# Router of a mixture of experts: the counts of picks as bf16 products, and the gate's rows built earlier in another PSUM bank

## What was changed

The counts become two bf16 products: A01 is written as bf16, the two constant matrices are copied to bf16 during `out2`, and both token tiles are multiplied in one product of 64 columns by each constant. VectorE adds the totals of the first tile itself. The transpose of the gate moves into the seventh tile of `out2`, its copy to ScalarE's part there, the spreading products ahead of the counts, and both go to PSUM bank 5; ScalarE copies the spread gate right after it has scaled the token rows. The zero products and the first half of the residual stay after the counts.

```diff
+        e.tensor_copy(CNT[:, 0, :], TWO[:, B_SLT:B_SLT + 128]).then_inc(s_cb, 1)
+        e.memset(CNT[:, 1, :], 1.0).then_inc(s_cb, 1)
...
             pe_raw_logits(e, (2, 3))
+            e.transpose(PS[5][0:8, 0:128], MOD[:, 2, 40:48, V2], ident).then_inc(s_rtp, 1)
...
+            if j == 7:
+                e.wait_ge(s_rtp, 1)
+                e.wait_ge(s_fd, 2)
+                e.activation(G8T[:, :], PS[5][0:8, 0:128], ACT.Copy).then_inc(s_g2, 1)
...
+        e.wait_ge(s_rtp, 3)
+        e.activation(G2Q[:, :], PS[5][:, 0:256], ACT.Copy).then_inc(s_g2, 1)
         e.wait_ge(s_rtd, at_step["eg"])
         e.activation(EG, EG, ACT.Exp).then_inc(s_rta, 1)
-        e.wait_ge(s_rtp, 2)
-        e.activation(G8T[:, :], PS[7][0:8, 0:128], ACT.Copy).then_inc(s_g2, 1)
         e.wait_ge(s_rtd, at_step["r1"])
         e.activation(R1, R1, ACT.Exp).then_inc(s_rta, 1)
-        e.wait_ge(s_rtp, 3)
-        e.activation(G2Q[:, :], PS[6][:, 0:256], ACT.Copy).then_inc(s_g2, 1)
...
     def pe_router(e):
-        pe_counts(e)
-        e.transpose(PS[7][0:8, 0:128], MOD[:, 2, 40:48, V2], ident).then_inc(s_rtp, 1)
         e.wait_ge(s_g2, 1)
         for j in range(2):
-            last = e.matmul(PS[6][:, 128 * j:128 * j + 128], TWO[0:8, B_PICK + 128 * j:B_PICK + 128 * j + 128], G8T[:, :],
-                            start=True, stop=True)
+            c = 128 * j
+            last = e.matmul(PS[5][:, c:c + 128], TWO[0:8, B_PICK + 128 * j:B_PICK + 128 * j + 128], G8T[:, :], start=True, stop=True)
         last.then_inc(s_rtp, 1)
+        pe_counts(e)
         e.wait_ge(s_zero, 1)
         e.wait_ge(s_rta, 8)
...
-        slt = TWO[:, B_SLT:B_SLT + 128]
+        e.wait_ge(s_cb, 2)
         e.wait_ge(s_rtd, at_step["a01"])
-        e.matmul(PS[4][:, 0:32], slt, A01[:, 0, :], start=True, stop=True)
-        e.matmul(PS[4][:, 32:64], slt, A01[:, 1, :], start=True, stop=False)
-        e.matmul(PS[4][:, 32:64], ONES[:, :], A01[:, 0, :], start=False, stop=True)
-        e.matmul(PS[4][:, 64:96], ONES[:, :], A01[:, 0, :], start=True, stop=False)
-        e.matmul(PS[4][:, 64:96], ONES[:, :], A01[:, 1, :], start=False, stop=True).then_inc(s_cnt, 1)
+        both = A01[:, :, :].rearrange("p a n -> p (a n)")
+        e.matmul(PS[4][:, 0:64], CNT[:, 0, :], both, start=True, stop=True)
+        e.matmul(PS[4][:, 64:128], CNT[:, 1, :], both, start=True, stop=True).then_inc(s_cnt, 1)
...
         e.wait_ge(s_cnt, 1)
-        e.tensor_copy(PC, PS[4][:, 0:96]).then_inc(s_rtd, c.up())
+        e.tensor_copy(TOT, PS[4][:, 64:96]).then_inc(s_rtd, c.up())
+        e.tensor_copy(PC[:, 0:32], PS[4][:, 0:32]).then_inc(s_rtd, c.up())
+        e.wait_ge(s_rtd, c.n - 1)
+        e.tensor_tensor(PC[:, 32:64], PS[4][:, 32:64], TOT, ALU.add).then_inc(s_rtd, c.up())
+        e.tensor_tensor(TOT, PS[4][:, 96:128], TOT, ALU.add).then_inc(s_rtd, c.up())
...
     def pe_first_gather(e):
 
         e.wait_ge(s_rta, 8)
+        e.wait_ge(s_g2, 2)
         e.wait_ge(X0.slot, 4)
```

More of the change, by code:

```diff
@@ L260, in block_program @@
     H2T = at("H2T", [128, 2, 1024], F32, o2)
-    G8T = at("G8T", [8, 128], F32, oG + 8 * KB)
+    G8T = at("G8T", [8, 128], F32, o2 + 22240)
+    CNT = at("CNT", [128, 2, 128], BF16, oZ + 19392)
+    A01 = at("A01", [128, 2, 32], BF16, oZ + 19904)
     G2Q = at("G2Q", [128, 256], F32, oG + 9 * KB)
@@ L315, in block_program @@
     s_mc, s_mn, s_num, s_hq, s_hr, s_hf, s_mt = (sem(n) for n in ("s_mc", "s_mn", "s_num", "s_hq", "s_hr", "s_hf", "s_mt"))
-    s_cnt, s_acc = sem("s_cnt"), sem("s_acc")
+    s_cnt, s_acc, s_cb = sem("s_cnt"), sem("s_acc"), sem("s_cb")
     s_fd, s_fp, s_fq, s_r5, s_root = (sem(n) for n in ("s_fd", "s_fp", "s_fq", "s_r5", "s_root"))
@@ L2445, in block_program @@
     R1, RD, WGT, IDF = small(2), small(2), small(2, 2), small(2, 2)
-    AA, A01, PR, PC = small(4, 32), small(2, 32), small(4, 32), small(96)
+    AA, PR, PC, TOT = small(4, 32), small(4, 32), small(64), small(32)
     PP, S0, S1b, BIG, GS, BLK, POS = (small(4) for _ in range(7))
@@ L2603, in top @@
                 e.max_index(ix[:, a, :].bitcast(U32), mx[:, a, :], src[:, a, :]).then_inc(s_rtd, c.up())
-        e.wait_ge(s_rtp, 1)
+        e.wait_ge(s_rtp, 2)
         e.wait_ge(s_root, 1)
@@ L2637, in dve_router @@
         e.wait_ge(s_rtd, c.n)
-        e.tensor_tensor(A01, A4[:, :, 0, :], A4[:, :, 1, :], ALU.add).then_inc(s_rtd, c.up())
+        e.tensor_tensor(A01[:, :, :], A4[:, :, 0, :], A4[:, :, 1, :], ALU.add).then_inc(s_rtd, c.up())
         at_step["a01"] = c.n
         e.wait_ge(s_cnt, 1)
-        e.tensor_copy(PC, PS[4][:, 0:96]).then_inc(s_rtd, c.up())
+        e.tensor_copy(TOT, PS[4][:, 64:96]).then_inc(s_rtd, c.up())
[3 more added lines that the diff above has]
+        e.tensor_tensor(TOT, PS[4][:, 96:128], TOT, ALU.add).then_inc(s_rtd, c.up())
         e.wait_ge(s_rtd, c.n)
-        e.tensor_scalar(IND, PC[:, 64:96], -16.5, 1.0 / CAP, ALU.add, ALU.mult).then_inc(s_rtd, c.up())
+        e.tensor_scalar(IND, TOT, -16.5, 1.0 / CAP, ALU.add, ALU.mult).then_inc(s_rtd, c.up())
         e.tensor_tensor(PR.rearrange("p (a k) n -> p a k n", a=2), A4,
```

## What the kernel has to compute

```python
def hier_moe(h, w_rg, b_rg, w_re, b_re, w1, w3, w2):
    gp = jax.nn.softmax((h @ w_rg + b_rg).astype(jnp.float32), axis=-1)
    g_w, g_idx = lax.top_k(gp, 1)
    ...
    e_w, e_loc = lax.top_k(ep, TOP_K_EXPERTS)
    weights = g_w * e_w / jnp.sum(e_w, axis=-1, keepdims=True)
    expert_id = g_idx * EXPERTS_PER_GROUP + e_loc
    ...
    counts = jnp.bincount(flat_e, length=N_EXPERTS)
    ...
    dest = pad_start[sorted_e] + (jnp.arange(n_assign) - cnt_start[sorted_e])
    ...
    xs = h[row_tok].reshape(n_blocks, MOE_BLOCK_ROWS, d)
    ...
    return (jax.nn.silu(xb @ w1[e]) * (xb @ w3[e])) @ w2[e]
...
        x = x + g2[:, None, :] * moe      # g2: the gate, one row of 1024, the same for every token
```

## Where the time went without the edit

| what | before |
|---|---|
| time, median of 3 runs (lowest to highest) | 1600.33 us (1599.8 to 1601.4) |
| time of the profiled execution | 1602.65 us |
| its span in the trace | 1600.9 us |
| PE busy | 1393.3 us (87%) |
| DVE busy | 713.4 us (45%) |
| ACT busy | 523.7 us (33%) |
| DMA, mean over the span | 247 GB/s |

### Profiler output for the unedited kernel

One profiled execution on the slowest core, in us unless ns is written; L12 is line 12 of the kernel. 1 busy time (PEld: TensorE's weight loads), 2 busy tenths in 40 slices (PEclk: granted clock), 3 DMA queues, 4 the chain that ended last, 5 costly groups with the idle time before them and its releaser, 6 DMA issues.

```text
span 1600.9 us, 24658 instructions
## 1 busy us (share of the span) xinstructions
PE 1393.3 (87%) x10283; PEld 1047.7 (65%) x10284; DVE 713.4 (45%) x1301; ACT 523.7 (33%) x975; POOL 59.2 (4%) x52
## 2 busy tenths in 40 slices
PE   6999999999999999978999989999896667676565
PEld 3754577877778776846999989898653333333232
DVE  4456445555565654565656666576421111101101
ACT  4436424222122223554544445555320000000001
POOL 1000022000000012001000000000000000000000
PEclk8999999999999999999999999999898797778877
DMA  9637345645654552807356338245799999999996
GB/s 358 264 148 248 105 181 193 205 164 203 251 201 154 203 196 101 232 4 251 115 183 200 126 86 280 80 135 208 296 422 422 425 424 424 424 424 424 423 424 266
DMA packets 172651, 395.03 MB, mean 247 GB/s; under 512 B 11620, under 2 KB 124792, under 8 KB 150776
## 3 DMA queue, kind: packets, MB, share of 16 engines
q1 hardware_dynamic: 171816, 391.91, 65.7%
q10 hardware_dynamic: 720, 1.49, 0.2%
HBM read 392.32 MB, written 1.05 MB: 246 GB/s over the span
## 4 chain that ended last, share of the span: by engine, by line
PE 67%; DMA 21%; ACT 4%; DVE 4%; issue 2%; SPq 1%; POOL 0%; DVEq 0%; ACTq 0%; POOLq 0%
DMA R<-in_w_dram 20%; PE ps L987 15%; PE ps L988 14%; PE ps L993 14%; PE ps L2833 3%; PE ps L1009 2%; PE ps L1010 2%; PE ps L1015 2%; PE ps L2882 2%; DMA R<-in_w_ada_dram 1%; PE ps L1303 1%; PE ps L1360 1%; PE ps L2911 1%; PE ps L628 1%; PE ps L1334 1%
## 5 line engine op out<-in xcount | busy, mean ns | idle before, releaser
L956 DVE TENSOR_TENSOR WL<-R,WH 128x1024 fp32r<-128x1024 f32 (+1 forms) x202 | 225.3, 1129 | 149.3 <-ACT WH L946 149.2
L2833 PE MATMUL ps<-R,XG 128*32 128x256 f32 x2048 | 175.9, 505 | 122.0 <-DMA R<-in_w_dram 115.8
L987 PE MATMUL ps<-HH,WH 128*128 128x256 f32 (+2 forms) x872 | 274.5, 335 | 0.3 <-ACT WH L946 0.3
L988 PE MATMUL ps<-HL,WH 128*128 128x256 f32 (+2 forms) x872 | 270.8, 332 | 0.0
L946 ACT ACTIVATE WH<-R 128x1024 fp32r<-128x1024 f32 (+1 forms) x202 | 191.1, 961 | 155.4 <-PE ps L993 117.3
L2833 PEld LDWEIGHTS ps<-R,XG 128*32 128x32 f32 x2048 | 87.3, 139 | 204.5 <-issue 189.0
L987 PEld LDWEIGHTS ps<-HH,WH 128*128 128x128 f32 (+1 forms) x872 | 165.4, 190 | 25.0 <-issue 5.1
L988 PEld LDWEIGHTS ps<-HL,WH 128*128 128x128 f32 (+1 forms) x872 | 164.8, 189 | 16.3
L993 PE MATMUL ps<-HH,WL 128*128 128x256 f32 (+2 forms) x872 | 164.5, 330 | 0.0
L987 PE MATMUL ps<-GH,WH 128*128 128x512 f32 (+1 forms) x480 | 154.1, 340 | 0.0
L988 PE MATMUL ps<-GL,WH 128*128 128x512 f32 (+1 forms) x480 | 153.4, 339 | 0.0
(11 more groups left out here) (490 smaller groups left out, 1768.2 us busy)
## 6 DMA issues: line engine op xcount, KB each, us to landing
R<-in_w_dram SPq DMA_DIRECT2D x192, 1024.0 KB, 22.6
R<-in_w_ada_dram SPq DMA_DIRECT2D x72, 1024.0 KB, 7.1
R<-in_w_gate_up_dram SPq DMA_DIRECT2D x40, 1024.0 KB, 7.9
R<-in_w_in_dram SPq DMA_DIRECT2D x20, 1024.0 KB, 8.7
R<-in_w_down_dram SPq DMA_DIRECT2D x16, 768.0 KB, 4.4
R<-in_w_down_dram SPq DMA_DIRECT2D x16, 640.0 KB, 4.3
R<-in_w_in_dram SPq DMA_DIRECT2D x8, 512.0 KB, 7.2
R<-in_w_out_dram SPq DMA_DIRECT2D x16, 256.0 KB, 8.4
```

The costliest lines, as they stand in the source:

```text
L956: last = e.tensor_tensor(L, w, H.bitcast(F32), ALU.subtract)
L987: e.matmul(b[0:n, 0:N], H[:, k, 0:n], xh(k, N), start=(k == 0), stop=False)
L988: e.matmul(b[0:n, 0:N], H[:, k, 0:n], xl(k, N), start=False, stop=False)
L2833: mm = e.matmul(PS[4][32 * g:32 * g + 32, 0:256], x[:, 4 * hf + k, :], w[g // 2][:, k, 256 * (g % 2):256 * (g % 2) + 256], start=(hf == 0 ...
```

## Expected

The weight stream was taken to set the time, with its standstill at 1140 to 1142 us passing on gains. An earlier gather and clock rise gave 3.2 to 3.5 us, less some loss 3.1: 1597.2 us, range 1595.8 to 1599.2.

## Measured

Change in run time: -0.19%.

| what | before | after |
|---|---|---|
| time, median of 22 runs (lowest to highest) | 1600.99 us (1597.07 to 1602.67) | 1597.74 us (1594.59 to 1600.21) |
| ratio, 95% interval | | 0.9981 (0.9976 to 0.9987) |
| time of the profiled execution | 1602.65 us | 1598.26 us |
| its span | 1600.9 us | 1596.5 us |
| PE, DVE, ACT busy | 1393.3, 713.4, 523.7 us | 1385.1, 713.7, 523.5 us |

The kernel became 3.25 us faster by the medians. Single runs of one kernel lie up to 5.6 us apart, so only the medians can tell. The two profiled executions differ by 4.4 us, and 1.35 us of that lie ahead of the place of the change, where the programs are nearly the same: the output projection's last eight products began at 1122.85 us before and at 1121.50 us after.

A forecast was written before the change was run, and what follows sets the result against it.

The forecast's parts named there:

- what the first gather gains the end gains: Weight stream, standing still at 1140 to 1142 us: time gained by the first gather and work behind it reaches the end.
- 0.5 us of wait for the counts: VectorE before the slots: counts held it 2.43 us in ten passes; two passes should take 0.5 us.
- the split copies and adds: VectorE behind the counts: split copies and adds were to add some 0.35 us.
- The forecast of 1.55 us for the slots: VectorE's slots ahead of the gather: a net 1.55 us, ready at 1137.65 in place of 1139.2 us.
- its zero products and residual: TensorE ahead of the gather: 5.1 us of work, to start at 1132.45 and end at 1137.6 us.
- The gate's transpose: Inside the output projection: the moved transpose was to cost back about 0.1 us.
- The granted clock: Clock up to the gather: rising earlier, 3.2 to 3.5 us gained, held likelier; staying at 1141, 1.8 us gained.
- the unbroken work of zero products and residual: TensorE since 1136.4 us: if this work raised the clock to 1.00, the rise comes earlier too.
- The step that missed by a little: First gather: starts at about 1137.65 us, 3.6 us earlier, and still takes 3.52 us if the clock rises earlier.
- some loss: Deduction from the likelier clock case's 3.2 to 3.5 us, leaving 3.1 us gained; no size of its own given.
- The chance of 0.52 for within 0.2%: Whole kernel: within 0.2% (3.2 us) 0.52, faster 0.44, slower 0.04.

## Afterwards

### Why the prediction was right

The main cause is that the counts became short: two bf16 products of 64 columns in place of five float32 products of 32. Two chains of work end at the first gather, VectorE's slots and TensorE's zero products and residual, and both wait for the counts. VectorE's wait for them fell from 2.43 to 0.45 us, and TensorE came to the work behind them about 2 us sooner. With this part alone, and the gate's work left behind the counts, the first expert began 2.67 us earlier and the kernel took 1598.38 in place of 1601.22 us. The gate's move added the rest: alone it gave 1.64 us at the first expert (1599.80 in place of 1601.22 us), on top of the counts 0.62 us. Together both made the first expert begin 3.29 us earlier, and the kernel 3.25 us faster (1597.74 against 1600.99 us). The parts do not add up to 4.31 us, because the gather waits for two chains, and each part relieves them unequally.

Point by point:

- That what the first gather gains the end gains, as the weight stream stands still until its rooms come free there: right. With the gate's move alone the first expert began 1.64 us earlier and the time fell by 1.42 us; with 32 more zero products put between counts and residual it began 3.26 us later and the time rose by 4.38 us (interval 2.6 to 5.8 us), and the kernels between lie in order. From the first expert's start to the end of the span the seven profiled kernels all took 453.3 to 454.5 us.
- VectorE: 0.5 us of wait for the counts was forecast and 0.45 came; the split copies and adds cost 0.24 us (0.54 from the first copy to the next step, before 0.30), and 0.35 was forecast. The forecast of 1.55 us for the slots, measured from the projection, came out as 1.63 us (ready 16.35 us after the start of the projection's last eight products before, 14.72 us after).
- TensorE: its zero products and residual took 5.14 us (1131.11 to 1136.25) against 5.12 us before, and could start right behind the counts, as forecast. They ended within 0.03 us of the slots.
- The gate's transpose, moved into the output projection, was to cost 0.1 us: from one tile's last products to the next it is 5.01 us in place of 4.98.
- The granted clock was the open question, 0.50 or 1.00 in the gather, and the forecast held it likelier that it rises earlier too. It did, at about 1136.2 us in place of 1141.0, 5.3 us after the counts began and before the gather. The Trainium skill, page TensorE: Matmul & The Clock Gate, section What's actually happening, has the clock throttled by default, and "activity releases the throttle"; the trace agrees in direction, as it rose behind these 5.3 us of work. But the reason that the forecast named for it, that the unbroken work of zero products and residual raises it, was not borne out. With the counts alone shortened two pauses of about 0.3 us were left in, and it rose all the same 5.3 us after the first count, while in the kernel before, with such pauses too, it rose 9.0 us after.
- The step that missed by a little is the gather, forecast with its old 3.52 us at the full clock. It took 3.76 us, and the clock is not the reason: with 12 zero products put ahead of the counts it was 1.00 from the counts on, and the gather took 3.75 us. It takes 3.52 us where it follows the residual without a wait (before, with the counts alone, and behind the 32 zero products), and 3.75 to 3.76 us in every run where it waits for the slots. Most of that difference is an overlap. In TensorE's timeline of the kernel before, the gather starts at 1141.09, 0.16 us before the residual ends at 1141.25, and lasts 3.68 us from there; behind a wait there is nothing to overlap. What makes up the last 0.08 us no run shows.

```profile
1141.09 3.68 PE L2775 MATMUL ps<-SLOT,H2T 128*128 128x64 f32 x32
```

The gain of 3.1 us was the sum of 3.2 to 3.5 us less "some loss", for which the forecast had no term, and 3.25 us were measured. The loss that came, 0.24 us in the gather (which began 3.53 us earlier, with 3.6 forecast), had not been worked out, so it is in part luck that the forecast came this close. The chance of 0.52 for within 0.2% against 0.44 for faster was as near the line as the result, whose interval (0.13 to 0.24%) spans 0.2%.

What stays open: why the clock rose 9.0 us after the first count in the profiled execution of the kernel before, and 5.2 to 5.5 us after it in four others (the whole change, each part alone, and the 32 zero products). Each kernel has one profile. Of the 2.67 us gained by the short counts alone, 0.78 us come from the clock rising within the residual (2.52 in place of 3.30 us); without them 1.9 us are left, and the timed interval (1.6 to 4.6 us) holds both. An estimate from the same rows: had the clock risen before at D + 14.6, as in these four, the residual would have ended about 1.7 us sooner, and the whole change would be worth about 1.6 us. The timed interval of the whole change, 2.1 to 3.8 us, lies above that, so the late rise seems to be the usual one in the kernel before; no run shows it directly.

### What to carry to other kernels

Where a stage ends with a join of two engines, compute the arrival of each one, before and after: a part of a change pays only until the other chain is last, and here the counts served both chains and the gate only one. Counts of zeros, ones and twos need no float32: on these small matrices the five float32 products cost 2.35 us (ten instructions at 0.50 of the clock) and the two bf16 ones about 0.3 us (two instructions), which pays even with three more VectorE operations behind (0.24 us). How much of this is the type and how much the number of products, no run separates. And before a few microseconds are dismissed in a kernel that streams weights at full rate most of the time, look for the place where the stream stands still; what is gained there stays.

### What the runs showed of the hardware

The clock's fall is not wholly tied to a place in the program. D is again the start of the output projection's last eight products. In six of the seven profiled kernels the clock fell between D + 4.4 and D + 4.5, in the seventh at D + 7.7. Up to the counts this seventh, with 32 more zero products behind the counts, is the same as the changed kernel, and TensorE idles from about D + 4.5 on in both. In the changed kernel the clock fell at D + 4.4, in the other it was still 1.00 at D + 7.6, after 3 us of idling:

```profile
1126.00:1127.00 1.00, 0.05 (x1) 0.00 (x0) 0.86 (x7) 1.00 (x3) 0.00 (x0) 0.50 0.87 340
```

```profile
1130.00:1131.00 1.00, 0.00 (x0) 0.00 (x0) 0.90 (x6) 1.00 (x4) 0.00 (x0) 1.00 1.10 451
```

The first line is of the changed kernel, the second of the one with the delay. The Trainium skill, the same page and section, calls the warm-up "run-variable"; these two traces show it for the fall. Work did not hold it up either: with 20 zero products ahead of the counts it fell at 1127.1 us, as the last gate products ended (1127.18) after several microseconds of work, and stayed at 0.50 until 1130.5 us while the zero products ran.
